# Two orders of the split products in an expert layer's second table (V)

## The diff under test

ScalarE now copies the weight's high part first and the gate's second, and hi_made is given by the second copy. TensorE does the high-by-high products of both tiles of a slab, then for each tile its high-by-low and its low-by-high products. The number of instructions of each kind is the same. The first and the last slab keep their products' order.

```diff
@@ split_hi_scalar
             tile = TILE0[name] + 2 * j + e
             s = START[name] + j
             slot = s % RING
+            a.eng.wait_ge(slab_landed[slot][e], i * (8 * per) + 16 * (s // RING + 1))
+            a.eng.wait_ge(hi_free, i * (2 * per) + (tile + 1))
+            ins = nc.scalar.activation(split_hi[:, e, :], ring[:, slot, e * D:(e + 1) * D], ACT.Copy)
             if name in ("v0", "v1"):
                 a.eng.wait_ge(lo_free, i * (2 * per) + (tile + 1))
-                nc.scalar.activation(gate_hi[:, e, :], at(gate, i, 2 * per * SEQ, (2 * j + e) * SEQ, SEQ), ACT.Copy)
-            a.eng.wait_ge(slab_landed[slot][e], i * (8 * per) + 16 * (s // RING + 1))
-            a.eng.wait_ge(hi_free, i * (2 * per) + (tile + 1))
-            nc.scalar.activation(split_hi[:, e, :], ring[:, slot, e * D:(e + 1) * D], ACT.Copy).then_inc(hi_made, 1)
+                ins = nc.scalar.activation(gate_hi[:, e, :], at(gate, i, 2 * per * SEQ, (2 * j + e) * SEQ, SEQ), ACT.Copy)
+            ins.then_inc(hi_made, 1)
@@ peer_out_tensor, body
+                    tile = first_tile + 2 * j
+
+                    def four(e, w, g):
+                        for n in range(NT):
+                            for nb in range(2):
+                                ins = product(e, w, g, n, nb)
+                                if n == 0 and nb == 0 and w is split_lo:
+                                    ins.then_inc(hi_free, 1)
+                        return ins
                     for e in range(2):
-                        tile = first_tile + 2 * j + e
-                        t.eng.wait_ge(hi_made, i * 16 + (tile + 1))
-                        for w, g in ((split_hi, gate_hi), (split_hi, gate_lo), (split_lo, gate_hi)):
-                            if g is gate_lo:
-                                t.eng.wait_ge(gate_lo_made, i * 16 + (TILES * l + 2 * j + e + 1))
-                            if w is split_lo:
-                                t.eng.wait_ge(lo_made, i * 16 + (tile + 1))
-                            for n in range(NT):
-                                for nb in range(2):
-                                    ins = product(e, w, g, n, nb)
-                                    if n == 0 and nb == 0 and w is split_lo:
-                                        ins.then_inc(hi_free, 1)
-                        ins.then_inc(lo_free, 1)
+                        t.eng.wait_ge(hi_made, i * 16 + (tile + e + 1))
+                        four(e, split_hi, gate_hi)
+                    for e in range(2):
+                        t.eng.wait_ge(gate_lo_made, i * 16 + (TILES * l + 2 * j + e + 1))
+                        four(e, split_hi, gate_lo)
+                        t.eng.wait_ge(lo_made, i * 16 + (tile + e + 1))
+                        four(e, split_lo, gate_hi).then_inc(lo_free, 1)
```

## What the kernel has to compute

```python
def peer(h, w_q, subkeys, u_tab, v_tab):
    def block(xb):
        ...
        g = jax.nn.softmax(cs.astype(jnp.float32), axis=-1)
        u = u_tab[e]
        a = jax.nn.gelu(jnp.einsum('pd,phkd->phk', xb, u).astype(jnp.float32), approximate=False)
        return jnp.einsum('phk,phkd->pd', g * a, v_tab[e].astype(jnp.float32)).astype(xb.dtype)
```

## The kernel as it stood

| | before |
| --- | --- |
| time, median of 3 (lowest to highest) | 2526.43 us (2525.45 to 2528.55) |
| the profiled execution's own time | 2524.33 us |
| its span | 2522.6 us |
| PE (TensorE matmul) busy | 2448.2 us, 97% |
| PEld (TensorE weight load) busy | 2109.6 us, 84% |
| DVE busy | 2042.9 us, 81% |
| ACT (ScalarE) busy | 1266.6 us, 50% |
| POOL (GpSimd) busy | 672.4 us, 27% |
| share of line 2088 (V's products) in the chain that ended last | 26% |

### One profiled run, no edit

How to read it: one execution, slowest core, us unless ns; L and a number is a source line. 1 busy time by engine, 2 the same in 40 slices (tenths; PEclk the granted TensorE clock), 3 DMA queues, 4 the chain that set the end, 5 groups by cost and what they waited for, 6 DMA issues and landing times.

```text
span 2522.6 us, 41648 instructions
## 1 busy us (share of the span) xinstructions
PE 2448.2 (97%) x14618; PEld 2109.6 (84%) x14618; DVE 2042.9 (81%) x3772; ACT 1266.6 (50%) x1825; POOL 672.4 (27%) x548
## 2 busy tenths in 40 slices
PE   5999999999999999999999999999999999999998
PEld 4779988888888877899988888887878799867987
DVE  7888899888778888869999787778887887777754
ACT  5544555655444445445555555444454544334443
POOL 2113777772000001017777750001011000110000
PEclk8999999999999999999999999999999999999999
DMA  9976877776667987366777766668977567863554
GB/s 351 353 266 235 266 187 191 187 173 219 203 209 253 307 291 272 124 225 168 184 193 190 177 182 228 205 207 310 312 266 266 214 206 263 320 245 122 180 179 150
DMA packets 226199, 572.51 MB, mean 227 GB/s; under 512 B 55777, under 2 KB 86753, under 8 KB 225778
## 3 DMA queue, kind: packets, MB, share of 16 engines
q1 hardware_dynamic: 122674, 431.56, 50.6%
q0 software_dynamic: 70000, 120.43, 17.9%
q10 hardware_dynamic: 33360, 18.36, 2.4%
HBM read 550.20 MB, written 20.06 MB: 226 GB/s over the span
## 4 chain that ended last, share of the span: by engine, by line
PE 83%; DVE 9%; DMA 4%; ACT 3%; issue 2%; SPq 0%; POOL 0%; DVEq 0%; ACTq 0%; POOLq 0%
PE ps L2088 26%; PE ps L1526 14%; PE ps L1530 7%; PE ps L2829 7%; PE ps L744 6%; PE ps L1459 5%; PE ps L2811 5%; PE ps L1507 4%; PE ps L2815 2%; PE ps L1511 2%; DMA ring<-in_stream 2%; PE ps L1815 1%; ACT split_hi L1559 1%; DVE split_lo L1606 1%; DVE gate L921 1%
## 5 line engine op out<-in xcount | busy, mean ns | idle before, releaser
L1559 ACT ACTIVATE split_hi<-ring 128x1024 fp32r<-128x1024 f32 x760 | 800.6, 1056 | 678.0 <-PE ps L1530 222.5
L1606 DVE TENSOR_TENSOR split_lo<-ring,split_hi 128x1024 fp32r<-128x1024 f32 x676 | 823.4, 1219 | 177.8 <-ACT split_hi L1559 171.8
L1582 POOL DMA_INDIRECT routes<-small x256 | 478.1, 1868 | 162.4 <-issue 93.3
L1526 PE MATMUL ps<-h_parts,split_hi 128*128 128x512 f32 x1536 | 387.2, 394 | 0.2
L1526 PEld LDWEIGHTS ps<-h_parts,split_hi 128*128 128x128 f32 x1536 | 275.8, 189 | 49.9 <-issue 0.9
L1556 ACT ACTIVATE gate_hi<-gate 128x256 fp32r<-128x256 f32 x252 | 105.2, 418 | 369.1 <-PE ps L2088 357.6
L2088 PE MATMUL ps<-split_hi,gate_hi 128*128 128x512 f32 x1024 | 281.0, 394 | 2.1 <-DVE gate_lo L1604 1.3
L2088 PE MATMUL ps<-split_hi,gate_lo 128*128 128x512 f32 x1024 | 277.0, 390 | 4.6 <-DVE gate_lo L1604 4.4
L2088 PE MATMUL ps<-split_lo,gate_hi 128*128 128x512 f32 x1024 | 277.8, 391 | 0.0
L2088 PEld LDWEIGHTS ps<-split_hi,gate_lo 128*128 128x128 f32 x1024 | 191.4, 188 | 48.1 <-DVE gate_lo L1604 7.6
L2088 PEld LDWEIGHTS ps<-split_lo,gate_hi 128*128 128x128 f32 x1024 | 191.0, 188 | 44.9 <-DVE split_lo L1606 5.2
(11 more groups left out here) (412 smaller groups left out, 3739.2 us busy)
## 6 DMA issues: line engine op xcount, KB each, us to landing
ring<-in_stream SPq DMA_DIRECT2D x776, 512.0 KB, 4.8
small<-in_mod POOLq DMA_DIRECT2D x104, 512.0 KB, 5.9
mod_w<-in_mod POOLq DMA_DIRECT2D x64, 512.0 KB, 5.7
gate<-in_mod POOLq DMA_DIRECT2D x44, 512.0 KB, 6.9
routes<-u_part SPq DMA_DIRECT2D x16, 1024.0 KB, 12.8
small<-routes ACTq DMA_DIRECT2D x120, 128.0 KB, 5.4
gate<-in_mod SPq DMA_DIRECT2D x8, 512.0 KB, 16.1
routes<-small POOLq DMA_INDIRECT x256
```

The lines of the kernel that those rows point to most:

```text
L1526: nc.tensor.matmul(ps[:, bank, :].rearrange("p (a n) -> p a n", a=2), split_hi[:, e, c * P:(c + 1) * P], h_parts[:, :, c, :], start=(c == ...
L1559: nc.scalar.activation(split_hi[:, e, :], ring[:, slot, e * D:(e + 1) * D], ACT.Copy).then_inc(hi_made, 1)
L1582: g.eng.indirect_dma_start(out=routes, out_offset=bass.IndirectOffsetOnAxis(ap=r_index[:, b, n:n + 1].bitcast(U32), axis=0), in_=r_weight[ ...
L1606: nc.vector.tensor_tensor(split_lo[:, e, :], ring[:, (START[name] + j) % RING, e * D:(e + 1) * D], split_hi[:, e, :].bitcast(F32), ALU.sub ...
```

## Forecast, written ahead of the run

The prediction took TensorE to bound V: 92 slabs losing 0.28 us each make 26 us, less 5 us gained from DVE's later low parts, +21 us. It forecast 2547 us, range 2529 to 2558.

## Measured

New time over old: 1.0063, so slower.

| | before | after |
| --- | --- | --- |
| time, median of 4 (lowest to highest) | 2525.94 us (2524.37 to 2528.55) | 2539.94 us (2536.81 to 2543.37) |
| ratio to before, 95% interval | | 1.0063 (1.0048 to 1.0078) |
| span of the profiled execution | 2522.6 us | 2539.1 us |
| V, both layers | 735.5 us | 747.6 us |
| the span less V | 1787.1 us | 1791.5 us |

The kernel became slower by 14 us by the medians, 16 (12 to 20) by the ratio. V's lengths are those of the windows from its first matmul to its last one's end. They account for 12.1 of the trace's 16.5 us. The other 4.4 lie outside V, where the change does nothing; in the six traces of this study that remainder of the span runs from 1786.5 to 1791.5 us, so I put them down to no cause.

The account below looks back on a forecast made before the run.

Parts of the forecast that it names:

- A wait for ScalarE in each slab: In V, TensorE waits about 0.3 us for the second tile's high parts, in about 46 slabs in each of two layers.
- The chain: In V, from the product giving hi_free through split_hi and gate_hi copies to the weight load: 1.89 us, wanted after 1.59.
- 0.28 us lost in each: TensorE's loss per affected slab of V: 92 times 0.28 us is 26 us over both layers.
- The slabs with routes' products hide it: In the sixteen odd slabs of the first 32, routes' products (0.64 us) stand between and hide ScalarE's wait.
- About 5 us back from DVE's low parts, no more: In V, low parts are asked for later, so DVE's lateness vanishes, giving back about 5 us at most.
- The sum of +21 us: Whole kernel: 26 us lost to waits for ScalarE less 5 us gained from later low parts, forecast 2547 us.

## Review

### Why the prediction was right, and which terms were off

The main cause: in the new order ScalarE has too little time for the second tile of a slab. Its low-by-high products now end the slab, its high-by-high products come second in the next, and both of its high parts have to be copied anew in between, one after the other. The weight load that starts those products comes 1.90 us after the product that frees split_hi, where 1.59 us are to be had, and a slab takes 5.67 to 5.71 us instead of 5.44. A spare buffer for that tile's gate_hi, with its copy made ahead of the weight's and the order of the products left as in the change, took the slab to 5.47 us and the kernel from 1.0063 times before to 0.9984 times (each timed beside the kernel before, in sets of runs of their own). This is shown, not only argued.

- *A wait for ScalarE in each slab, coming back each time since the wait delays the releasing product as well.* Right. The trace has 94 such waits, 48 and 46 in the two layers (about 92 were forecast).
- *The chain: 0.48 us from the start of the releasing product to ScalarE's start, 1.04 and 0.42 for the copies with an overlap of 0.1, and 0.05 for the handoff, 1.89 us.* Right almost to the hundredth: 0.48, 1.06, 0.40, 0.09, 0.05, together 1.90. The 0.05 had been read from TensorE to ScalarE; from ScalarE to the weight load it came out the same.
- *0.28 us lost in each (its own figures, 1.89 less 1.59, give 0.30).* Slightly too much: 0.23 to 0.27, about 0.25, which makes about 23 us in both layers and not 26. The loads behind a wait follow one another more closely (0.82 us for four instead of 0.91) and win part of it back.
- *The slabs with routes' products hide it.* Right: they take 5.57 us before and after, but for the first of each layer, slab 1 (5.58 and 5.59 before, 5.92 after).
- *About 5 us back from DVE's low parts, no more.* This is the step that failed. V grew by 12.1 us in the traces where the waits for ScalarE add about 23, so some 11 us came back. The prediction took the idle time in front of the high-by-low matmuls, 4.6 us, for the time lost. But a matmul of 512 columns is shown as 389 ns long and the next one starts 227 ns after it, so the first 0.16 us of a wait lies under the matmul before and counts as busy; and four matmuls behind a wait are shown as 1.20 us long instead of 1.07. In one slab with late DVE parts 0.99 us were lost, and the matmul rows show 0.48. The waits for split_lo, all 0.4 us or shorter, do not show in front of their matmuls at all. The weight-load rows of the same page before had nearly the right size:

```profile
L2088 PEld LDWEIGHTS ps<-split_hi,gate_lo 128*128 128x128 f32 x1024 | 191.4, 188 | 48.1 <-DVE gate_lo L1604 7.6
L2088 PEld LDWEIGHTS ps<-split_lo,gate_hi 128*128 128x128 f32 x1024 | 191.0, 188 | 44.9 <-DVE split_lo L1606 5.2
```

  They waited 12.8 us for DVE's low parts, and 1.1 us of that is left in the page after. The check on the size: with one strip chunk a slab for DVE instead of two in one slab out of eight, V of the kernel before fell from 734.8 to 725.6 us (start of the first matmul to start of the last), 9.2 us, of which the matmul row shows only half.
- *The sum of +21 us.* Measured +14 by the medians, +16 by the ratio. In V the two terms come to +12: 3 us less lost than forecast and 6 more given back. The trace is also 4.4 us longer outside V, for which no cause is shown; that the measured time lies nearer to the forecast than the +12 is no merit of the sum.

The two halves of the change do not add up. The order of the products alone costs 78 us (ratio 1.0311), for then ScalarE starts its gate copy only after the tile's last product and its weight copy after that, and a slab takes 6.30 us. The order of the copies alone gains 6 us by the ratio (0.9975), 4 by the medians. Together they cost about 15: under the new order of products, copying the weight first, which is freed sooner, saves some 60 us. More than half of what the new order of products gives back (6.8 of some 11 us in V) the new order of the copies gives without it.

### What to carry to other kernels

When products are regrouped, write down for each single buffer the time from its last use to its next first use, not only when it is needed in the slab: regrouping that gives the low parts more room took it from the high parts, 2.72 us to 0.91 us for the second tile. A wait in a chain that includes its own release comes back in every round, so 0.25 us, met in 94 of the 128 slabs of both layers, is 23 us. And read TensorE's waits from the idle time of its weight loads or from the distance between starts, since short waits count as busy time of the matmuls.

A loss that repeats in every slab can be a missing buffer: the Trainium skill, "Perfetto Trace Analysis", section "Optimization Strategy", says that the same gap again and again on the engine that should be full can mean too little room for the next tile. By that rule, this case agrees: one more buffer of 128 x 256 brought the slab from 5.71 or 5.67 to 5.47 us.

### What the runs showed of the hardware that was not expected

In these traces a wait of TensorE for late operands cost less than its own length. In the full change the load came 0.31 us late and the slab lost 0.27; with the products' order alone, the load had 0.96 us of idle time before it where loads in step have 0.04 (188 ns each, 227 from start to start), and the slab lost 0.86. In both traces the loads right after the wait are closer together.

The matmul rows leave out part of a wait at both of its ends. In the kernel before, high-by-low products that had waited for DVE are shown as starting together with their weight load, both at 806.41, where products in step start 0.22 us after theirs (804.65 and 804.87); the load's row shows 0.90 us of idle time and the matmul's 0.48. The granted clock stayed at 1.00 throughout V, with and without a wait in every slab.
